# Banded attention pass: PSUM banks divided between score buffers and output accumulators in another way

## The diff under test

PSUM has eight banks. Three score buffers of two banks and one accumulator bank per head become two score buffers and two accumulator banks per head. Groups alternate between the two sets, and the first product of a group waits for the emptying of the group before the last. With two score buffers `qk(n)` waits for the exponential of `n - 2`, and TensorE issues `qk(n + 1)` ahead of `pv(n)`. The order of VectorE's and the DMA queues' work, the three `pt` buffers and all arithmetic stay.

```diff
-            sc = [ps(S2, "sc%d" % i, [128, 1024], F32) for i in range(3)]
-            ac = [ps(S2, "ac%d" % i, [128, 512], F32) for i in range(2)]
+            sc = [ps(S2, "sc%d" % i, [128, 1024], F32) for i in range(2)]
+            ac = [[ps(S2, "ac%d%d" % (i, h), [128, 512], F32) for h in range(2)] for i in range(2)]
...
-                    s = sc[n % 3]
-                    if n >= 3:
-                        w.wait_ge(*S("exp").at(n - 3))
+                    s = sc[n % 2]
+                    if n >= 2:
+                        w.wait_ge(*S("exp").at(n - 2))
...
-                        if first and gi > 0:
-                            w.wait_ge(*S("freed%d" % h).at(gi - 1))
-                        o = ac[h]
+                        if first and gi > 1:
+                            w.wait_ge(*S("freed%d" % h).at(gi - 2))
+                        o = ac[gi % 2][h]
...
                 qk(0)
-                qk(1)
                 for n in range(len(units)):
-                    if n + 2 < len(units):
-                        qk(n + 2)
+                    if n + 1 < len(units):
+                        qk(n + 1)
                     pv(n)
...
-                        act.activation(out=pt[n % 3][:, :], in_=sc[n % 3][:, :], func=AF.Exp, scale=SCALE).then_inc(*S("exp").done(n))
+                        act.activation(out=pt[n % 3][:, :], in_=sc[n % 2][:, :], func=AF.Exp, scale=SCALE).then_inc(*S("exp").done(n))
```

More of the change, by code:

```diff
@@ L1354, in p2_scalar @@
                         act.activation(out=pt[n % 3][:, 0:24].rearrange("p (h c) -> p h c", h=2),
-                                       in_=sc[n % 3][:, :].rearrange("p (h c) -> p h c", h=2)[:, :, 0:12], func=AF.Exp, scale=SCALE).then_inc(*S("exp").done(n))
+                                       in_=sc[n % 2][:, :].rearrange("p (h c) -> p h c", h=2)[:, :, 0:12], func=AF.Exp, scale=SCALE).then_inc(*S("exp").done(n))
                     else:
-                        act.activation(out=pt[n % 3][:, :], in_=sc[n % 3][:, :], func=AF.Exp, scale=SCALE).then_inc(*S("exp").done(n))
+                        act.activation(out=pt[n % 3][:, :], in_=sc[n % 2][:, :], func=AF.Exp, scale=SCALE).then_inc(*S("exp").done(n))
             def p2_vector(dve, w):
@@ L1387, in p2_vector @@
                                 w.wait_ge(*S("freed%d" % h).at(gi - 17))
-                            dve.tensor_scalar(out=prd[hs, :], in0=ac[h][ho, 0:2], scalar1=1e-18, scalar2=None, op0=ALU.add).then_inc(*S("prd").done((hp, h)))
+                            dve.tensor_scalar(out=prd[hs, :], in0=ac[gi % 2][h][ho, 0:2], scalar1=1e-18, scalar2=None, op0=ALU.add).then_inc(*S("prd").done((hp, h)))
                         w.wait_ge(*S("prd").at((hp, 1)))
@@ L1393, in p2_vector @@
                             hs = slice(64 * h, 64 * h + 64)
-                            dve.tensor_tensor(out=opre[hs, hp, :], in0=ac[h][hs, 0:2], in1=prd[hs, :], op=ALU.mult).then_inc(*S("freed%d" % h).done(gi))
+                            dve.tensor_tensor(out=opre[hs, hp, :], in0=ac[gi % 2][h][hs, 0:2], in1=prd[hs, :], op=ALU.mult).then_inc(*S("freed%d" % h).done(gi))
                     for h in range(2):
@@ L1403, in p2_vector @@
                             dve.tensor_copy(out=nd[:, h, :].rearrange("p (t b m a) -> p b a t m", t=8, b=4, m=32, a=4)[:, b, a0:a0 + 2],
-                                            in_=ac[h][:, :].rearrange("p (r t m) -> p r t m", r=2, t=8)).then_inc(*S("freed%d" % h).done(gi))
+                                            in_=ac[gi % 2][h][:, :].rearrange("p (r t m) -> p r t m", r=2, t=8)).then_inc(*S("freed%d" % h).done(gi))
                         else:
@@ L1410, in p2_vector @@
                                 w.wait_ge(*S("d_den%d" % (k % 3)).at((k - 3, 1)))
-                            dve.tensor_tensor(out=tot[k % 3][:, h, :], in0=ac[h][:, :], in1=nd[:, h, TT * i:TT * i + TT], op=ALU.add).then_inc(*S("freed%d" % h).done(gi))
+                            dve.tensor_tensor(out=tot[k % 3][:, h, :], in0=ac[gi % 2][h][:, :], in1=nd[:, h, TT * i:TT * i + TT], op=ALU.add).then_inc(*S("freed%d" % h).done(gi))
                     for k in recip_at.get(gi, ()):
```

## The computation

```python
def dilated_attention_prompt(q, k, v):
    res = [dilated_group_prompt(q, k, v, w, d) for (w, d) in DILATED_GROUPS]
    return merge_dilation_groups([r[0] for r in res], [r[1] for r in res], q.dtype)

def trunk_layer(x, ...):
    h = rms_norm(x, norm_mix_g)
    a_val, a_gate, q, k, v = split(h @ w_in)
    a = silu(layer_norm(depthwise_conv(a_val * sigmoid(a_gate))))
    o = attend(q, k, v)
    x = x + concat(a, o) @ w_out
    h = rms_norm(x, norm_ffn_g)
    g = depthwise_conv(h @ w_ffn_gate)
    return x + (silu(g) * (h @ w_ffn_up)) @ w_ffn_down
```

## Where the time went without the edit

| what | before |
| --- | --- |
| time, median of 3 | 3406.77 us (3406.74 to 3532.28) |
| profiled execution: time, span | 3403.14 us, 3401.6 us |
| PE, DVE, ACT busy over the span | 71%, 46%, 42% |
| pass 1213 to 1784 us: PE, DVE, ACT busy | 456.7, 236.2, 297.0 us of 571 |
| granted TensorE clock in the pass | 0.90 of full speed |

### Its profile

The page is one execution under the profiler, slowest core; times in us unless marked ns, Lnnn a source line. Parts: engine busy times, 40 slices in busy tenths (PEclk is TensorE's granted clock), DMA queues, the critical chain, the costliest instruction groups (busy, mean ns, idle before and its releaser), DMA issues. The chain is left out here.

```text
span 3401.6 us, 63125 instructions; the slowest of 8 cores (3365.8 to 3401.6 us)
## 1 busy us (share of the span) xinstructions
PE 2411.9 (71%) x20882; PEld 1545.8 (45%) x20882; DVE 1566.3 (46%) x3186; ACT 1435.3 (42%) x2608; POOL 400.6 (12%) x933
## 2 busy tenths in 40 slices
PE   0999888335555557788886805888888878888875
PEld 0544434134444423444442305565555555655544
DVE  1189989332222224344442314555445555554433
ACT  2876665221111134555550024444445554444432
POOL 0000022100000010000000001222122222221210
PEclk9999999655555578889898957999999999999988
DMA  8443242649999664433318892000001000000000
GB/s 225 151 129 103 101 149 94 152 74 165 164 159 165 111 209 140 139 104 91 112 44 247 279 283 81 26 26 26 26 32 44 27 26 26 26 26 26 32 30 11
DMA packets 128204, 347.27 MB, mean 102 GB/s; under 512 B 27454, under 2 KB 69662, under 8 KB 119084
## 3 DMA queue, kind: packets, MB, share of 16 engines
q0 software_dynamic: 22800, 134.98, 19.1%
q1 hardware_dynamic: 100476, 191.47, 17.3%
q10 hardware_dynamic: 4608, 16.78, 1.3%
HBM read 338.86 MB, written 88.56 MB: 126 GB/s over the span
## 5 line engine op out<-in xcount | busy, mean ns | idle before, releaser
L1701 PE MATMUL pg<-h2T,wg_sb 128*128 128x256 bf16 x2816 | 380.7, 280 | 147.7 <-ACT gbuf L1776 141.3
L1357 ACT ACTIVATE pt<-sc 128x1024 bf16<-128x1024 f32 x288 | 294.5, 1023 | 271.2 <-PE sc L1245 271.1
L1705 PE MATMUL pu<-h2T,wu_sb 128*128 128x256 bf16 x2816 | 377.6, 279 | 0.0
L1854 DVE SCALAR_TENSOR_TENSOR gcv<-gbuf,fcw_sb,gcv 128x256 f32<-128x256 f32 x704 | 341.1, 485 | 74.6 <-DVE gcv L1854 0.9
L1701 PEld LDWEIGHTS pg<-h2T,wg_sb 128*128 128x128 bf16 x2816 | 271.5, 100 | 214.2 <-issue 174.7
L1675 PE MATMUL pd<-wd_sb,uT 128*128 128x512 bf16 x1408 | 314.2, 379 | 45.4 <-DVE xm L1817 45.4
L662 DVE SCALAR_TENSOR_TENSOR cacc<-glu,caw_sb,cacc 128x512 f32<-128x512 f32 x480 | 339.7, 779 | 0.0
L1705 PEld LDWEIGHTS pu<-h2T,wu_sb 128*128 128x128 bf16 x2816 | 281.7, 100 | 38.3
L1302 PE MATMUL ac<-pt,VW 128*128 128x128 bf16 (+3 forms) x2028 | 206.7, 236 | 114.1 <-DVE nd L1403 81.8
L1761 ACT ACTIVATE gcv<-gcv 128x256 f32<-128x256 f32 x352 | 146.7, 417 | 276.6 <-DVE gcv L1854 275.2
L341 PE MATMUL pj<-hT,win_sb 128*128 128x512 bf16 (+1 forms) x1072 | 238.9, 383 | 16.2 <-DVE hT L628 14.2
(11 more groups left out here) (270 smaller groups left out, 3586.7 us busy)
## 6 DMA issues: line engine op xcount, KB each, us to landing
xt<-xp SPq DMA_DIRECT2D x49, 512.0 KB, 8.7
KA<-ck POOLq DMA_DIRECT2D x16, 1536.0 KB, 13.5
VA<-cv POOLq DMA_DIRECT2D x16, 1536.0 KB, 25.7
xm<-xmid SPq DMA_DIRECT2D x33, 512.0 KB, 5.4
xr<-xp SPq DMA_DIRECT2D x32, 512.0 KB, 15.3
xmid<-xr ACTq DMA_DIRECT2D x32, 512.0 KB, 8.4
y<-xo SPq DMA_DIRECT2D x32, 512.0 KB, 3.0
vd<-Vst SPq DMA_DIRECT2D x72, 192.0 KB, 2.8
```

The costliest lines, as they stand in the source:

```text
L1357: act.activation(out=pt[n % 3][:, :], in_=sc[n % 3][:, :], func=AF.Exp, scale=SCALE).then_inc(*S("exp").done(n))
L1701: m = pe.matmul(p[:, 0:256], wg_sb[:, c, ff * 128:(ff + 1) * 128], h[:, c, 0:256], start=(c == 0), stop=(c == 7))
L1705: m = pe.matmul(p[:, 0:256], wu_sb[:, c, ff * 128:(ff + 1) * 128], h[:, c, 0:256], start=(c == 0), stop=(c == 7))
L1854: dve.scalar_tensor_tensor(out=gc[:, 0:256], in0=gb[:, k:k + 256], scalar=fcw_sb[:, ff, k:k + 1], in1=gc[:, 0:256], op0=ALU.mult, op1=ALU. ...
```

## Timing with the edit

Change in run time: -1.4%.

| | before | after |
| --- | --- | --- |
| time | 3409.73 us (median of 4) | 3361.57 us (median of 4) |
| ratio to before, 95% interval | | 0.9856 [0.9837, 0.9875] |
| span of the profiled core | 3401.6 us | 3358.0 us |
| attention pass, median of the eight cores | 547.7 us (540.5 to 551.6) | 501.1 us (496.2 to 507.4) |
| a tile half (32 units) | 46.7 us | 44.7 us |

A forecast was written before the change was run, and what follows sets the result against it. TensorE was taken to set the attention pass's pace, held up by VectorE emptying single accumulators. Gains of 20 + 8 + 11 less 10 us gave 29 us, all on the path, hence 3378 us, range 3350 to 3402 us.

The forecast's parts named there:

- What bounds the pass: Attention pass: TensorE sets the pace, held up by VectorE emptying each head's only accumulator; at most 92.7 us to gain.
- the short waits of the residue groups: Residue groups of the attention pass: a second accumulator set removes TensorE's short waits for VectorE's copies, 8 us gained.
- the lead of one group: Five changes of head pair: TensorE does one more group while VectorE awaits the reciprocals, and keeps it; 20 us gained.
- waits for VectorE's additions: Attention pass: TensorE's short waits for the additions into tot go entirely, 10.9 us, entered as 11 us gained.
- lost by the shorter lookahead: 192 tile units: the product waits about 0.1 us for its exponential, each delay serving two units; 10 us lost.
- The other side: All 288 units: the exponential's chain costs 0.2 us each, 58 us, giving about 3425 us; slower by over 2%: 0.03.

## Afterwards

### Why the prediction was right in sign and range, and where its sum was off

The prediction was 3378 us in a range of 3350 to 3402 us; 3361.57 us was measured. It forecast a gain of 29 us, and about 49 us came. That the time fell into the range is in part luck: one term was far too high and three were too low, and the errors took something from each other.

**What bounds the pass: right.** TensorE sets the pace, and its waits for the single accumulator were what the change could take. With the shorter lookahead but a single set the kernel took 0.9997 times the time of before; only with the second set did it fall to 0.9856.

**The main cause.** The work is cut into groups that each fill one accumulator: 48 residue groups of two units and 48 tile groups of four. In every group TensorE had to wait until VectorE had emptied the accumulator that the group before had just filled. A residue group took 3.99 us with one set and 3.17 us with two, both at full granted clock: 0.82 us, which would be 39 us if all 48 ran so undisturbed. With VectorE's waits for the DMA round trip of the denominators removed from both kernels, TensorE stood nowhere for more than 1 us behind VectorE, and the pass took 482.6 us with one set and 433.0 us with two: 49.6 us come without any long stand, from the short waits less what the shorter lookahead costs. On a core at the same granted clock in both (0.99) it was 45.9 us. The Trainium skill, page "Perfetto Trace Analysis", section "Matmuls", asks that independent matmul groups rotate through different PSUM banks so that emptying one overlaps the next group's matmuls; by that rule each group's wait goes away, and the trace agrees (a wait of 0.53 us in an undisturbed residue group before, none after).

**The step that failed: the short waits of the residue groups, taken as 8 us.** They are worth 6.2 us in each pair's residue part where VectorE's waits for DMA were removed (33.8 to 27.6 us), 37 us in six. In the two kernels themselves that part became 5.3 us shorter at each of the four changes of pair with a load beside them (49.6 to 44.3 us), 6.8 us at the one without (35.1 to 28.3 us) and 5.4 us in the first pair (34.3 to 28.9 us), 33 us in all. I had read the total of TensorE's waits for VectorE's copies, 81.8 us, as a few long ones with a small rest, and the small rest as its own price. The long stands are indeed 59.1 us of the total, so the rest is 22.7 us, not 8. And the recorded idle time understates the cost: a recorded 0.53 us was 0.82 us in the period of the group. The period, read from one group's first product to the next one's, gives the price at once.

**A second step that failed: the lead of one group, taken as 20 us on top.** I had expected that at each of five changes of pair, while VectorE waits for the reciprocals to arrive by DMA, TensorE would use the second set to do one more group and keep that lead. The arrival does hold VectorE: with that wait removed from the kernel before, the pass fell from 547.7 to 482.6 us. But TensorE's long stands were nearly all at four changes, those with a load of K, Q and V beside them, and the second set shortened them little: stands of more than 1 us were 55.8 us before and 48.8 us after (medians of the eight cores), and VectorE came out of its wait with two groups to empty instead of one. In time nothing came on top. Removing the round trip was worth 65 us with one set and 68 us with two, and a pair beside a load became 7.3 us shorter (2.0 in its tile part, 5.3 in its residue part), less than the 8.3 us without the round trip (2.1 and 6.2). A group that stands for long has no short wait of its own to lose, which fits, but no run isolates it. The low clock around the stands is part of what is left: granted 0.91 and 0.93 in the pass before and after, 0.98 and 0.99 without the round trip.

**The tile groups: both terms too small, their difference too.** I set 11 us of waits for VectorE's additions against 10 us lost by the shorter lookahead. A pair's tile part took 46.7 us before, 44.7 us after, and 41.7 us when, in the changed kernel, half of each exponential was left out so that nothing waits for it. If that last figure is taken as TensorE's own time, the accumulator cost 5.0 us a pair (30 us in six) and the lookahead takes 3.0 us back (18 us in six): a net 12 us where I had 1. The mechanism of the lookahead was as foretold: the product waits for an exponential that used to have a whole unit to spare, and a group of four units takes 5.62 us where it takes 5.28 without that wait.

**The other side**, by which the kernel would have become slower, was the exponential's chain: 0.2 us in each of 288 units, 58 us of loss. It didn't come: the residue units, about 1.6 us long, hide the exponential wholly (a group of two takes 3.17 us, and takes the same with half of the exponential left out), and the tile units lose 0.085 us each (0.34 us in four).

### What to carry to other kernels

A single accumulator that another engine must empty costs its handover in every group, however small one wait looks; price it by the period of the group, not by the idle time that the wait list shows, and split the list's total into long and short waits before sizing either. Here the second buffer removed handovers that were shorter than a group; of the stands whose end was set by something outside, a DMA round trip, it left most (48.8 of 55.8 us). Buffers taken from another use have their own price: here the shorter lookahead costs 3 us in each pair of heads, which still leaves the exchange well in front.

### What the runs showed of the hardware

- Idle time on TensorE as recorded was 0.53 us in a group whose period was 0.82 us longer. The records of the two heads' products fell apart into two of 0.38 us in place of one of 0.61 us, 0.15 us more, and 0.14 us showed as idle time nowhere.
- The releaser of a wait can be wrong where several semaphores are waited for: 35 waits of 0.16 us put down to VectorE disappeared when only ScalarE's exponential was shortened, from 1.02 to 0.60 us.
- TensorE's granted clock fell to half of full speed (1.2 GHz) around the stands at the changes of pair (0.79 and 0.82 over 48 us from a load on, before and after). In the whole pass it was low for 94 us before and 70 us after (medians of cores), and for 18 and 5 us with the round trip removed.
- A 4 KB load of the denominators, issued at 1589.56 us while K, Q and V of a later pair were being loaded, released VectorE only at 1599.33 us. The median of the 48 such loads in the pass was 1.9 us from issue to landing. No run took the large loads away, so that they are the reason is not shown. The two rows of the kernel after, and the row of all 48 (KB each, median us):

```profile
1589.56 0.34 SPq L1476 DMA_DIRECT2D rd<-dend  x1
...
1599.33 0.17 DVE L1362 TENSOR_SCALAR rd<-rd 128x8 f32<-128x8 f32 x1 [7.75 <-DMA rd<-dend]
```

```profile
rd<-dend SPq DMA_DIRECT2D x48, 4.0 KB, 1.9
```
